# A transformer block on eight cores: the last MLP chunk in a half-released tile, earlier norms, other load and bank order

## The edit

1. The last chunk of w_ff2 is laid into the first half (tokens 0 to 511) of each of the 16 rows of H2T, and the rows of ln2 into the second halves, in 16 pieces of 256 numbers. The last chunk of w_ff1 runs all groups of the first token half before those of the second. The order of the loads and of the groups in the last pass changes, and `ln2_finish` comes after the group that follows a tile's last.
2. Tile 5 of x is loaded during g, the others after it; the first output groups are tile 5, then tile 0 with its emptying put behind the last mixing step; the banks are given out in another order.
3. Chunks of w_ada and their flushes are put later, in g, in the output projection and in the first MLP pass.
4. In the q stage one of two copies of the transposed probabilities moves from ScalarE to VectorE.

```diff
-        WC = mk("WC", "C", 0, BF16, [16, 512])
-        LN2G = mk("LN2G", "C", 16384, F32, [2048])
-        LN2B = mk("LN2B", "C", 24576, F32, [2048])
+        WCP = [mk("WC%d" % k, "C", k * 2048, BF16, [512]) for k in range(16)]
+        LNP = [mk("LNP%d" % k, "C", k * 2048 + 1024, F32, [256]) for k in range(16)]
+        WCall = H2Tall.ap[:, :, 0:512]
+        LNall = tiles["C"][:, :].rearrange("p (k n) -> p k n", k=16)[:, :, 256:512]
+        LN2G, LN2B = LNall[:, 0:8, :], LNall[:, 8:16, :]
...
-                at_tr(k - 1, 0, "scalar" if qphase else "vector")
+                at_tr(k - 1, 0, "vector")
...
-        def wout_group(W, n, t):
+        def wout_group(W, n, t, defer=False):
...
+            def evac():
+                vec(lambda e: e.tensor_tensor(out=tmp.ap, in0=pb.ap, in1=GATE[n].ap, op=ALU.mult), [pb, GATE[n]], [tmp])
+                vec(lambda e: e.scalar_tensor_tensor(out=xb.ap, in0=xb.ap, scalar=ALPHA, in1=tmp.ap, op0=ALU.mult, op1=ALU.add), [xb, tmp], [xb])
+                ln_part(t, n)
+            if defer:
+                return evac
+            evac()
...
-                ada_flush()
+                if gi == 5:
+                    load_xt(5)
+                if gi - 2 in g_ada:
+                    ada_flush()
                 g_tail()
...
-        ada_flush()
         use_banks(range(8))
-        for t in (5, 0, 1, 2, 3, 4):
-            dma("sync", Xall.ap[:, t, :], x_tm[t * 128:(t + 1) * 128, :], "x%d" % t, "slot", writes=X[t])
         wslots[0] = (0, 1, 2)
         Wo0 = wload("wout", 0)
+        for t in range(5):
+            load_xt(t)
         g_mix(NT - 2)
-        wout_group(Wo0, 0, 0)
-        wout_group(Wo0, 0, 1)
+        use_banks([0, 1, 2, 3])
+        wout_group(Wo0, 0, 5)
+        ev = wout_group(Wo0, 0, 0, True)
         g_mix(NT - 1)
+        ev()
         for t in (6, 7):
-            dma("sync", Xall.ap[:, t, :], x_tm[t * 128:(t + 1) * 128, :], "x%d" % t, "slot", writes=X[t])
+            load_xt(t)
+        use_banks([2, 3, 6, 7, 0, 1, 4, 5])
...
-        wo_ada = {(0, 3): 17, (1, 3): 18, (2, 3): 19}
+        wo_ada = {(0, 4): 17, (1, 3): 18, (2, 3): 19}
         for n in range(3):
             W = Wo0 if n == 0 else wload("wout", n)
-            for t in range(NT):
-                if n > 0 or t > 1:
-                    wout_group(W, n, t)
+            for t in (range(NT) if n > 0 else (1, 2, 3, 4, 6, 7)):
+                wout_group(W, n, t)
                 if (n, t) in wo_ada:
                     ada_chunk(wo_ada[(n, t)])
-                elif (n, t - 1) in wo_ada:
+                elif ada_pend:
                     ada_flush()
...
-                            if gi in (3, 8):
-                                ada_chunk(20 + gi // 8)
-                            elif gi in (5, 10):
+                            if gi in (6, 11):
+                                ada_chunk(20 + gi // 11)
+                            elif gi in (8, 13):
                                 ada_flush()
...
+                order = [(m, tg) for m in range(4) for tg in range(2)]
+                if p == 3 and c == 3:
+                    order = [(m, tg) for tg in range(2) for m in range(4)]
...
-                W2 = [wload("ff2", 12 + n) for n in range(3)] + [WC]
-                dma("gpsimd", WC.ap, w_ff2[15].rearrange("p (k n) -> p k n", k=16), "wc", "slot", writes=[WC])
...
-                order = [(n, t) for n in (0, 1) for t in range(4)] + [(n, t) for t in range(4) for n in (2, 3)]
-                order += [(n, t) for t in range(4, NT) for n in range(4)]
-                done = 0
+                W2 = [wload("ff2", 12), wload("ff2", 13), None, None]
+                dma("gpsimd", WCall, w_ff2[15].rearrange("p (k n) -> p k n", k=16), "wc", "slot", writes=WCP)
+                W2[2] = wload("ff2", 14)
+                dma("sync", LN2G, ln2_g.partition_broadcast(128).rearrange("p o (a b) -> p (o a) b", b=256), "ln2p", "group", writes=LNP[0:8])
+                dma("sync", LN2B, ln2_b.partition_broadcast(128).rearrange("p o (a b) -> p (o a) b", b=256), "ln2p", "group", writes=LNP[8:16])
+                order = [(0, 0), (1, 0), (3, 0), (0, 1), (1, 1), (2, 0), (3, 1), (2, 1)]
+                order += [(n, t) for t in range(2, NT) for n in (0, 1, 3, 2)]
+                fin = None
                 for n, t in order:
                     ffn2_group(p, n, t, W2[n])
-                    if n == 3:
+                    if fin is not None:
+                        ln2_finish(fin)
+                        fin = None
+                    if n == 2:
                         ln_var(t)
-                        if t >= 1:
-                            ln2_finish(t - 1)
-                ln2_finish(NT - 1)
+                        fin = t
+                ln2_finish(fin)
```

More of the change, by code:

```diff
@@ L810, in wout_group, with load_xt @@
             xb = X[t][n]
-            vec(lambda e: e.tensor_tensor(out=tmp.ap, in0=pb.ap, in1=GATE[n].ap, op=ALU.mult), [pb, GATE[n]], [tmp])
-            vec(lambda e: e.scalar_tensor_tensor(out=xb.ap, in0=xb.ap, scalar=ALPHA, in1=tmp.ap, op0=ALU.mult, op1=ALU.add), [xb, tmp], [xb])
-            ln_part(t, n)
+            def evac():
[5 more added lines that the diff above has]
+            evac()
+        def load_xt(t):
+            dma("sync", Xall.ap[:, t, :], x_tm[t * 128:(t + 1) * 128, :], "x%d" % t, "slot", writes=X[t])
         g_ada = {6: 15, 11: 16}
@@ L952, in ffn2_group @@
             g, tt = t // 4, t % 4
-            mm_group(pb.ap, [(HID[kc][g].ap[:, tt * 128:(tt + 1) * 128], W.ap[:, kc, :]) for kc in range(16)],
-                     [W] + [HID[kc][g] for kc in range(16)], [pb])
+            wap, wrd = (WCall, WCP) if W is None else (W.ap, [W])
+            mm_group(pb.ap, [(HID[kc][g].ap[:, tt * 128:(tt + 1) * 128], wap[:, kc, :]) for kc in range(16)],
+                     wrd + [HID[kc][g] for kc in range(16)], [pb])
             vec(lambda e: e.tensor_tensor(out=tmp.ap, in0=pb.ap, in1=GATE[n].ap, op=ALU.mult), [pb, GATE[n]], [tmp])
@@ L965, in ln2_finish @@
             ln_rstd(t)
+            mv = MV[t]
             for c0, c1 in (((0, 4),) if t < NT - 1 else ((0, 2), (2, 4))):
-                ln_apply(t, LN2G, LN2B, c0, c1)
+                xs = Xall.ap[:, t, c0 * 512:c1 * 512].rearrange("p (a b) -> p a b", b=256)
+                g, b = LN2G[:, 2 * c0:2 * c1, :], LN2B[:, 2 * c0:2 * c1, :]
+                vec(lambda e, xs=xs, g=g: e.scalar_tensor_tensor(out=xs, in0=xs, scalar=mv.ap[:, 0:1], in1=g, op0=ALU.subtract, op1=ALU.mult),
+                    X[t][c0:c1] + [mv] + LNP[0:8], X[t][c0:c1])
+                vec(lambda e, xs=xs, b=b: e.scalar_tensor_tensor(out=xs, in0=xs, scalar=mv.ap[:, 4:5], in1=b, op0=ALU.mult, op1=ALU.add),
+                    X[t][c0:c1] + [mv] + LNP[8:16], X[t][c0:c1])
                 dma("sync", y[t * 128:(t + 1) * 128, c0 * 512:c1 * 512], Xall.ap[:, t, c0 * 512:c1 * 512], "out", "group", reads=X[t][c0:c1])
@@ L989, in build_program @@
                 W = wload("ff1", 4 * p + c)
[L990 to L993, removed]
+                order = [(m, tg) for m in range(4) for tg in range(2)]
+                if p == 3 and c == 3:
+                    order = [(m, tg) for tg in range(2) for m in range(4)]
+                for m, tg in order:
+                    ffn1_group(W, c, m, tg)
+                    if p == 0 and (m, tg) == (1, 1):
                         ada_chunk(20 + c)
-                    elif p == 0 and m == 2:
+                    elif p == 0 and (m, tg) == (2, 1):
                         ada_flush()
@@ L1004, in build_program @@
             else:
-                W2 = [wload("ff2", 12 + n) for n in range(3)] + [WC]
-                dma("gpsimd", WC.ap, w_ff2[15].rearrange("p (k n) -> p k n", k=16), "wc", "slot", writes=[WC])
-                dma("sync", LN2G.ap, ln2_g.partition_broadcast(128), "ln2p", "group", writes=[LN2G])
-                dma("sync", LN2B.ap, ln2_b.partition_broadcast(128), "ln2p", "group", writes=[LN2B])
-                order = [(n, t) for n in (0, 1) for t in range(4)] + [(n, t) for t in range(4) for n in (2, 3)]
-                order += [(n, t) for t in range(4, NT) for n in range(4)]
-                done = 0
+                W2 = [wload("ff2", 12), wload("ff2", 13), None, None]
[6 more added lines that the diff above has]
+                fin = None
                 for n, t in order:
                     ffn2_group(p, n, t, W2[n])
-                    if n == 3:
+                    if fin is not None:
+                        ln2_finish(fin)
+                        fin = None
+                    if n == 2:
                         ln_var(t)
-                        if t >= 1:
-                            ln2_finish(t - 1)
-                ln2_finish(NT - 1)
+                        fin = t
+                ln2_finish(fin)
         P.finalize()
```

## What the kernel has to compute

```python
mod = silu(c) @ w_ada + b_ada              # 6 rows of 2048: shift, scale, gate (mixer), shift, scale, gate (MLP)
h = x * (1 + scale) + shift
q, k, v, u, g = split(h @ w_in)            # 2048 -> 3584
attn = windowed_attention(rope(q), rope(k), v, context k and v, sink)   # 8 heads of 128
g = layer_norm(gelu(g)); mixed = w_s @ g (in chunks of 128 tokens) + b_s
mix = concat(attn, gelu(u) * mixed) @ w_out
x = layer_norm(ALPHA * x + gate_mix * mix)                              # ln1
ff = square(relu((x * (1 + scale2) + shift2) @ w_ff1)) @ w_ff2          # 2048 -> 8192 -> 2048
x = layer_norm(ALPHA * x + gate_mlp * ff)                               # ln2
```

## Baseline

| | us |
|---|---|
| median of three runs | 1565.69 (1564.42 to 1569.07) |
| the profiled execution, its own time | 1563.37 |
| its span on the slowest core (core 1) | 1561.8 |
| spans of the eight cores | 1550.4 to 1561.8 |
| TensorE busy (matmul) | 1371.9 (88%) |
| VectorE busy | 683.1 (44%) |
| ScalarE busy | 317.5 (20%) |

### One profiled run, no edit

The page is one execution under the profiler, slowest core; times in us unless marked ns, Lnnn a source line. Parts: engine busy times, 40 slices in busy tenths (PEclk is TensorE's granted clock), DMA queues, the critical chain, the costliest instruction groups (busy, mean ns, idle before and its releaser), DMA issues.

```text
span 1561.8 us, 19877 instructions; the slowest of 8 cores (1550.4 to 1561.8 us)
## 1 busy us (share of the span) xinstructions
PE 1371.9 (88%) x7430; PEld 663.4 (42%) x7430; DVE 683.1 (44%) x1263; ACT 317.5 (20%) x541; POOL 47.3 (3%) x91
## 2 busy tenths in 40 slices
PE   1233789999888899899999999999999999999893
PEld 0111355566433344444444444444444444444341
DVE  0000467788665656932343221343122343114698
ACT  0111256556553004531000111000111000110000
POOL 1100000000000000000000000000000000000000
PEclk9855799999998899999999999999999999999997
DMA  9999987577637995678644353534535344356212
GB/s 176 179 208 217 228 138 126 97 126 123 121 68 146 248 184 104 115 126 144 108 82 81 61 102 54 91 72 70 92 54 98 64 79 84 56 106 127 63 81 108
DMA packets 21214, 179.93 MB, mean 115 GB/s; under 512 B 3200, under 2 KB 6016, under 8 KB 10112
## 3 DMA queue, kind: packets, MB, share of 16 engines
q0 software_dynamic: 12912, 153.59, 55.2%
q1 hardware_dynamic: 8208, 25.07, 4.8%
HBM read 311.26 MB, written 8.39 MB: 205 GB/s over the span
## 4 chain that ended last, share of the span: by engine, by line
PE 71%; DMA 12%; DVE 8%; issue 5%; ACT 2%; another core or an unknown queue 1%; DVEq 0%; ACTq 0%; POOL 0%; SPq 0%; POOLq 0%
PE ps L336 29%; PE psd L336 29%; DMA regW<-w_ada 6%; PE ps L476 5%; DMA regC<-xT 2%; DMA regC<-w_ff 2%; PE ps L344 2%; DMA regA<-x_tm 2%; DVE regA L872 1%; ACT regD L325 1%; DVE regA L960 1%; DVE regD L955 1%; DVE regA L793 1%; PE ps L655 1%
## 5 line engine op out<-in xcount | busy, mean ns | idle before, releaser
L336 PE MATMUL ps<-regC,regW 128*128 128x512 bf16 (+1 forms) x1104 | 240.5, 377 | 1.8 <-ACT regC L325 1.8
L336 PE MATMUL psd<-regC,regW 128*128 128x512 bf16 x1040 | 228.4, 379 | 0.0
L336 PEld LDWEIGHTS ps<-regC,regW 128*128 128x128 bf16 x1104 | 108.0, 98 | 131.4 <-issue 6.2
L325 ACT ACTIVATE regD<-ps 128x512 f32<-128x512 f32 (+1 forms) x93 | 58.4, 628 | 515.8 <-PE ps L336 510.5
L336 PEld LDWEIGHTS psd<-regC,regW 128*128 128x128 bf16 x1040 | 101.6, 98 | 123.1 <-issue 1.4
L944 DVE TENSOR_TENSOR regW<-regD 128x512 bf16<-128x512 f32 x64 | 44.3, 692 | 196.2 <-ACT regD L325 196.2
L336 PE MATMUL ps<-regW 128*128 128x512 bf16 x480 | 113.4, 379 | 0.0
L336 PE MATMUL psd<-regW,regB 128*128 128x512 bf16 x480 | 113.4, 379 | 0.0
L336 PE MATMUL ps<-regW,regB 128*128 128x512 bf16 x480 | 113.4, 379 | 0.0
L336 PE MATMUL psd<-regW 128*128 128x512 bf16 x480 | 113.4, 379 | 0.0
L955 DVE TENSOR_TENSOR regD<-ps,regD 128x512 f32<-128x512 f32 x64 | 44.1, 689 | 109.2 <-PE ps L336 109.2
(11 more groups left out here) (147 smaller groups left out, 1479.6 us busy)
## 6 DMA issues: line engine op xcount, KB each, us to landing
regW<-w_ff POOLq DMA_DIRECT2D x31, 2048.0 KB, 15.5
regW<-w_ada POOLq DMA_DIRECT2D x24, 2048.0 KB, 18.4
regW<-w_in POOLq DMA_DIRECT2D x7, 2048.0 KB, 17.9
regC<-xT POOLq DMA_DIRECT2D x16, 640.0 KB, 42.8
regA<-x_tm SPq DMA_DIRECT2D x8, 1024.0 KB, 25.4
regW<-w_out POOLq DMA_DIRECT2D x4, 2048.0 KB, 21.3
y<-regA SPq DMA_DIRECT2D x7, 1024.0 KB, 3.9
regD<-b_ada SPq DMA_DIRECT2D x8, 256.0 KB, 47.7
```

The costliest lines, as they stand in the source:

```text
L325: return e.activation(out=out_ap, in_=in_ap, func=func, **kw)
L336: ins = te.matmul(ps_ap, lhsT=l, rhs=r, start=(i == 0), stop=(i == n - 1))
```

## On the chip

The kernel now needs 0.89% less time.

The changed kernel takes 1553.23 us (median of five runs, 1551.59 to 1556.13). Against the kernel before, run on the same chip, the ratio is 0.9911, with a 95% interval of 0.9888 to 0.9935: about 14 us faster, where 26 us were forecast. Executions in which the cores of one die had a much lower granted clock (0.81 to 0.90 where it is else about 0.95) are left out of all times here.

What follows compares the result with a forecast made beforehand. The prediction took the kernel as bound by TensorE in its long middle part, losing time at stage changes, and by VectorE in the last stage. Gains add: 11 + 5 + 3 + 9 - 2 = 26 us, giving 1540 us, between 1529 and 1554.

Steps and rivals of the forecast that it cites:

- Output projection: From the last projection into the output projection: TensorE's 8.1 us wait for VectorE to empty a bank shrinks; 11 us less.
- The last point: Entering the output projection: the x load that VectorE stands behind (24.23 us of loading) gets a tile shorter; within the 11 us.
- The point on two more groups: Entering the output projection: TensorE can run two groups more, about 3.5 us each, before needing VectorE; within the 11 us.
- Flushes in g: Two flushes ahead of the output projection come one group too early, 6.5 us of TensorE waiting in total; 5 us less.
- First pass of w_ff1: Start of the MLP: TensorE busy 26.57 of 32 us, VectorE soon limits again; 3 us of the 5.4 gained.
- Last stage: Last stage, limited by VectorE: earlier norms fill its idle 10.4 and 6.2 us; 9 of 16.6 us gained.
- Copies moved to VectorE in the q projection: q projection: 14 copies moved to VectorE cost perhaps 2 us.
- The feared way to the slower side: Interleaved norm rows and last chunk land 25 us late, VectorE waits with every norm, q copies cost more: 1572 us.

## Review

### Why the prediction was right about the direction and wrong about the size

The main cause: the kernel became about 14 us faster, where 26 us were forecast, and nearly all of that is the last stage. With the last MLP pass's part of the change put alone into the kernel before, the time was 1557.07 us (ratio 0.9927), against 0.9911 for the whole change. The other terms, of which a net 17 us were expected, gave nothing on the slowest core: at the end of the first pass of w_ff1 it was at 757.1 us, before at 755.5 us. The output projection there came to wait for the last tiles of x, which cost TensorE 17.4 us and took back 8.2 of the 11.3 us that g had gained; small differences in the other stages took the rest.

*Output projection, forecast 11 us less, measured 8.2 us more on the slowest core.* This step failed. It said that VectorE, and TensorE behind it, stand behind the load of the first x tile, that TensorE could run two groups more before it needs VectorE, and that the load would be a tile shorter. The last point was false on the trace that was there: in the kernel before, the first x tile (tile 5) was issued at 407.6 us on the slowest core and was there by 418.2 us, 68 us ahead of the end of g, though its line stands after g in the program. The queue of SyncE had nothing ahead of it and only waited for the bytes to come free, so moving the line up moved nothing. The load that was waited for was tile 1; it took 24.2 us before and 23.3 us after, and landed 0.1 to 0.2 us ahead of the chunk of w_out beside it both times. The point on two more groups held: the wait of 8.1 us is gone, and on the core with the shortest output projection the stage took 128.9 us, against 133.7 to 138.4 us on the eight cores before. But on the slowest core it was outweighed, because the forecast looked at the first x tiles of the stage and not at the last. A stage that begins 9 us earlier asks for tile 7 earlier, but the 1 MB tiles 0 to 4, 6 and 7, a chunk of w_out and two chunks of the next weights have to pass in the same 60 us, with the DMA engines busy all the time (share 0.92 from 477 to 505 us, 1.01 from 505 to 545 us). Tile 7 landed at 538.6 us on the slowest core after the change and at 538.5 us before it. Before, VectorE waited 14.4 us for x in all: 10.2 for tile 1, which gave TensorE its 8.1 us, and 4.2 for tile 7, which gave it none. After, VectorE stood 28.0 us for x tiles in all, and two flushes handed 17.4 us of waiting to TensorE. On the fastest core tile 7 landed at 518.1 us, the flushes waited 1.8 us, and that core ended at 1529.0 us. On the four cores where tile 7 was early (518.1 to 521.3 us) the stage took 128.9 to 135.4 us, on the other four 139.8 to 149.1 us.

Two runs show both links. With the second chunk of w_out held back until tile 4 of x had landed, neither VectorE nor TensorE waited for x on the slowest core, TensorE waited 7.0 us for the held chunk instead, and the kernel took 1544.1 us. With the loads left as they are and the flushes put later, tile 7 was as late as before on the slowest core (537.0 us), VectorE waited 28.6 us for x, TensorE only 6.3 us, and the kernel took 1544.7 us. Each gives back about 9 us. Even so the output projection took 136.5 and 135.8 us on these kernels' slowest cores, 2 to 3 us less than before and not 11: in each a new wait, of 7.0 and 6.3 us, stands where the 8.1 us were.

*Flushes in g, forecast 5 us, measured 11.3.* The forecast was that TensorE's stalls at two flushes would go; a flush finishes a chunk of w_ada and waits for a copy that VectorE makes. The mechanism was right, and the 5.7 us that the waits gave were near the forecast; what it left out was the clock. The waits for VectorE's copies fell from 6.5 to 0.8 us. Most of the rest came with TensorE's clock: before, the stalls were followed by a stretch (470 to 486 us) at a mean granted clock of 0.80, that is partly at 1.2 GHz, in which 32 matmuls took 9.04 us; after, g ran at 1.00 throughout and 32 took 7.07 us. The two lines of before (the stretch with its granted clock third from the end, then the matmuls):

```profile
470.00:486.00 16.00, 15.49 (x72) 7.92 (x72) 8.58 (x24) 5.79 (x9) 0.00 (x0) 0.80 0.46 77
...
472.40 9.04 PE L336 MATMUL psd<-regW,regA 128*128 128x512 bf16 x32
```

TensorE was busy 66.37 us in g before and 61.14 us after, for the same 384 matmuls. That the clock fell because of the stalls is an inference from this order of events; no run changed the one without the other.

*First pass of w_ff1, forecast 3 us less, measured 1.6 us more.* The forecast said that VectorE soon limits the stage again, and then still counted 3 us. On both slowest cores VectorE empties the transposes of the second token half only at about 651 us, behind the norms of four tiles. TensorE's waits there come to 5.4 us before (for a chunk and for a copy) and to 5.0 us after (3.0 for the transposes, 0.7 for a copy, 1.3 for a chunk that was issued 9.5 us later). The waits changed their names and kept their sum, and the mean granted clock between 628 and 660 us is 0.95 where it was 1.00.

*Last stage, forecast 9 us, measured 13.4 on the slowest core, 7.8 with this part alone in the kernel before.* Right: VectorE, which limits the stage, starts its norms earlier and idles less (2.75 of 14 us between 1440 and 1454 us, 6.2 before). The 13.4 us set the longest of before against nearly the shortest of after: over the eight cores the stage took 137.8 to 143.0 us before, 129.5 to 132.7 us with the whole change and 132.2 to 135.8 us with this part alone. The differences between the last two go with the third chunk of w_ff2, which TensorE wants about 17 us after its issue and which landed after 15.7 to 20.2 us; no run moved this chunk alone.

*Copies moved to VectorE in the q projection, forecast 2 us more, measured 0.1.* VectorE had room: it was busy 71.1 of 87.9 us in that stage on the slowest core after, 66.5 of 88.0 us before.

*The feared way to the slower side*, that norm rows and the last chunk would land 25 us late in short pieces, did not come: on the slowest core the chunk landed 17.9 us after its issue, before it was wanted, and the rows 19.3 us after theirs at most, and no engine waited for either.

### What to carry to other kernels

When a stage is made to start earlier, look up in the trace when the last load that it needs lands, not the first, and what else is in flight there; where the DMA engines are full, an earlier start alone buys only an earlier wait. Keep instructions that TensorE depends on out from behind VectorE instructions that wait for a load: three flushes moved by some groups gave as much as a new order of the loads. And the metric is the slowest core: a change can bring the fastest core forward by 21 us and the slowest by 12, and one core's trace doesn't show that.

### What the runs showed of the hardware

A transfer of 1 MB that shared its time with a weight chunk on another queue often finished about when the chunk did, and not after its share of the bytes. On all eight cores of the changed kernel tile 1 of x and a chunk of w_out, issued within 0.2 us of each other, landed within 0.7 us of each other. On core 7 tile 1 of x, issued at 477.5 us, landed at 500.8 us, and the chunk of w_out issued at 477.6 us landed at 500.9 us; tiles 2, 3 and 4 followed 2.6 to 3.2 us apart, and then tile 6 took 13.9 us, until 523.3 us, beside a chunk of w_ada that was there at 525.5 us. With the chunk of w_out held back, and so no chunk in flight, tiles 1 to 4 landed 3.1 to 3.7 us apart on the slowest core. It isn't always so: on core 2 of the changed kernel tile 6 landed 10.7 us ahead of the chunk of w_ada beside it.

The Trainium skill ("DMA: Bandwidth & Descriptors", section "Issuing engines are not separate DMA queues") says that transfers started by different engines run on the same 16 DMA engines and interleave; the traces agree, by the landings just named.

A few microseconds in the order of issues went with much. On the four cores where tile 4 landed within 2 us of the issue of the chunk of w_ada, tile 6 landed 3.8 to 4.6 us after that issue; on the four where tile 4 came 3.1 to 8.3 us after it, tile 6 came 10.5 to 20.7 us after it (on core 3 it was there at 505.3 us, on core 7 at 523.3 us, with tile 7 behind it). With the chunk of w_out held back, tile 7 landed 8 to 10 us after its issue on the four cores where it was issued 1 to 2 us before that chunk, and 20 to 22 us after it on the four where it was issued 1 to 2 us behind the chunk. Cores 3 and 7 differ by 17.7 us in this stage of the changed kernel.

The cores differ in pairs. In all five executions of the changed kernel one core of each neighbouring pair is slower, by 5.1 to 22.6 us; in the profiled one it is the core that begins its attention scores 1.7 to 3.9 us later, and its tiles are the late ones. The DMA engines of the four slower cores moved 225 to 248 GB/s between 477 and 505 us, those of the other four 260 to 271. That the two cores of a pair take bandwidth from each other would fit this; no run here shows it.

The 2 MB chunk that was laid down in 16 pieces of 1 KB a row took 17.9 us from issue to landing on core 7 of the changed kernel, and 15.4 to 18.4 us over the eight cores; the whole chunk just before it took 17.0 us on core 7 and 12.5 to 17.0 us over the eight, 0.9 to 4.8 us less core by core. How much of that is the pieces and how much the other loads in flight, no run separates.
